# A transformer layer on 8 cores: weight units 6 and 7 load ahead of unit 5, one wait moved, and another order inside the attention gaps

## The chip, the cores and the metric

The kernel runs on all 8 cores of one Trainium2 chip. The metric is the device time of the slowest core in microseconds (us), as a median over runs.

## What is computed

One layer over 2048 tokens of width 1024: differential attention beside multi-scale pooling, a cross attention to 256 memory rows, and an MLP. All data are float32.

```python
def reference(x, mem, ...):
    h = _rmsnorm(x, norm_mix_pre)
    q, k, v, u = split(h @ w_in)                    # 512 columns each; rope on q and k
    s = q @ k.T * 64 ** -0.5                        # 4 heads x 2 components, causal
    p = softmax(s)
    o_attn = (p[:, :, 0] - lam * p[:, :, 1]) @ v    # then rmsnorm per head, subln_gain
    o_pool = _multiscale_pool(u, pool_w, pool_scale)
    x = x + _rmsnorm(concat([o_attn, o_pool]) @ w_out, norm_mix_post)
    cq = _rmsnorm(x, norm_cross_pre) @ w_cq         # 4 heads of 256
    ck, cv = split(_rmsnorm(mem, norm_mem) @ w_ckv)
    x = x + _rmsnorm((softmax(cq @ ck.T / 16) @ cv) @ w_co, norm_cross_post)
    z = square(relu(_rmsnorm(x, norm_mlp_pre) @ w_up)) @ w_down
    return x + _rmsnorm(z, norm_mlp_post)
```

## The kernel before

Every core computes the keys and values of all 16 token tiles and the queries of its own two tiles (rows r = 0 and r = 1), and then the rest of the layer for its own 256 tokens. A float32 product is made of three matmuls of high and low parts, so each operand is split first: ScalarE writes the high part, VectorE the low part. All weights after the projections come as 52 units of 1 MB: a DMA into one of the raw buffers, then ring_hi (L753) and ring_lo (L1250) in one of the ring's places; units 0 to 3 are "ck", 4 to 7 "mix" (the output projection of the attention stage). Unit 5 goes into a raw buffer that shares its place with exponentials of row 1, which is why it waits for the transposes of head 2; units 4, 6 and 7 use other buffers. From tile 8 on, the "gaps" between the projections of keys and values hold the attention of row 0: scores of one component, the transposes of the combined probabilities of the head before, and the product with the values. Semaphores alone order the engines, each of which runs its own instructions in order; DMAs are issued in order by SyncE.

```python
def raw_slot(j):                       # EARLY_RAWS = (3, 0, 1, 0, 1), RAWS = 3
    return EARLY_RAWS[j] if j < len(EARLY_RAWS) else j % RAWS

def gap_after(t, what):                # FIRST_GAP = 8
    g = 2 * (t - FIRST_GAP) - (1 if what == W_K else 0)
    if g < 0:
        return None, None, None
    h, c = g // 2, g % 2
    row = (h, 0, c) if h < HEADS else None
    moved = (h - 1, 0, c) if 1 <= h <= HEADS else None
    used = (h - 1, 0, 0) if c and 1 <= h <= HEADS else (h - 2, 0, 1) if not c and 2 <= h <= HEADS + 1 else None
    return row, moved, used
```

Of the kernel before, what the change touches and what calls it, by code (L numbers as in the profile page):

```python
# [27 lines left out]
TILES = S // P  # L28
# [46 lines left out]
def raw_slot(j):  # L75
    return EARLY_RAWS[j] if j < len(EARLY_RAWS) else j % RAWS
# [16 lines left out]
ROW = {row: i for i, row in enumerate(ROWS)}  # L93
# [16 lines left out]
def first_chunk(i):  # L110

    return sum(CHUNKS[r] for _, r, _ in ROWS[:i])


def chunk_before(at):

    return max((n for n in range(at) if CHUNK_BANK[n] == CHUNK_BANK[at]), default=None)


def combines_after(h, r, n):  # L120

    return h + 1 if r == 0 else HEADS + 2 * h + n // 2 + 1


def gap_after(t, what):
# [10 lines that stand above are left out]
# [44 lines left out]
def build(nc, a, out):  # L180
    with ExitStack() as stack:
# [3 lines left out]
        def sem(name):  # L185
            return stack.enter_context(nc.semaphore(name))
# [177 lines left out]
        x_hi_done, x_lo_done, v_copied = sem("x_hi_done"), sem("x_lo_done"), sem("v_copied")  # L364
# [42 lines left out]
        def k_bank(t):  # L407
            return (2, 0, 1, 3)[t] if t < TOGETHER else 5 if t == TILES - 1 else 0

        def v_bank(t):  # L410
            return 4 + t if t < TOGETHER else 4 if t == TILES - 1 else 1
# [30 lines left out]
        def e0(h, r):  # L442
            return (e0_a if r == 0 else e0_b)[h % 2]
# [4 lines left out]
        def aT(step):  # L448
            h, r, n = step
            return (aT_a if r == 0 else aT_b)[VS[step] % 2]  # L450

        with nc.Block() as block:

            @block.sync
            def _(sp):
# [70 lines left out]
                def unit_load(j):  # L526
                    if j == 0:
                        sp.wait_ge(k_mm, TILES)
                    elif j <= 2:
                        sp.wait_ge(v_mm, TILES)  # L530
                    elif j <= 4:
                        sp.wait_ge(ring_lo_done, j - 1)
                    elif j == 5:
                        sp.wait_ge(aT_mm, VS[2, 1, 3] + 1)
                    else:
                        sp.wait_ge(ring_lo_done, j - RAWS + 1)
                    sp.dma_start(raws[raw_slot(j)], a["stream"][j]).then_inc(raw_in[raw_slot(j)], 16)

                for j in range(5):
                    unit_load(j)  # L540
                sp.wait_ge(shift_done, len(ROWS))
                sp.dma_start(gain_mix_post, a["norm_mix_post"].partition_broadcast(P)).then_inc(post_gain_in, 16)
                for j in range(5, 8):
                    unit_load(j)
                sp.wait_ge(value_mm, len(VALUE_STEPS))
                sp.dma_start(gain_cross_post, a["norm_cross_post"].partition_broadcast(P)).then_inc(cross_gain_in, 16)
                for j in (8, 9):
# [431 lines left out]
            def _(dve):  # L979
# [100 lines left out]
                def row_max(row, ns=None):  # L1080

                    _, r, _ = row
                    i = ROW[row]
                    at, n_chunks = first_chunk(i), CHUNKS[r]
                    for n in ns or range(n_chunks):
                        dve.wait_ge(scores_mm, at + n + 1)
                        scores = ps[:, CHUNK_BANK[at + n]]
                        m = n - (n_chunks - 2)
                        if m < 0:
                            dve.tensor_reduce(chunk_max[:, i, n:n + 1], scores, AX.X, ALU.max).then_inc(chunk_maxed, 1)  # L1090
                        else:
                            dve.tensor_tensor_reduce(scores, scores, mask[:, m * BANK:(m + 1) * BANK], op0=ALU.add,
                                                     op1=ALU.max, scale=1.0, scalar=-3e38,
                                                     accum_out=chunk_max[:, i, n:n + 1]).then_inc(chunk_maxed, 1)
                    if n < n_chunks - 1:
                        return
                    dve.wait_ge(chunk_maxed, at + n_chunks)
                    dve.tensor_reduce(minus_max[:, i:i + 1], chunk_max[:, i, :n_chunks], AX.X, ALU.max, negate=True
                                      ).then_inc(shift_done, 1)
# [316 lines left out]
            def _(pe):  # L1416
# [91 lines left out]
                def scores(row, ns=None):  # L1508
                    h, r, c = row
                    i = ROW[row]  # L1510
                    for n in ns or range(CHUNKS[r]):
                        at = first_chunk(i) + n
                        bank, before = CHUNK_BANK[at], chunk_before(at)
                        if before is not None:
                            pe.wait_ge(exp_done, before + 1)
                        if i == ROW[0, 1, 0]:
                            pe.wait_ge(k_lo_done, 4 * n + 4)
                        if (i, bank) == (ROW[0, 1, 0], AT_BANK):
                            pe.wait_ge(spread_copied, 2)
                        if (i, bank) == (ROW[0, 1, 0], k_bank(TILES - 1)):  # L1520
                            pe.wait_ge(rope_done, len(ROTATIONS))
                        if (i, bank) == (ROW[0, 1, 1], O_BANK):
                            pe.wait_ge(o_copied, 1)
                        if (i, bank) == (ROW[0, 1, 1], v_bank(TILES - 2)):
                            pe.wait_ge(v_copied, TILES - 1)
                        keys = kst[:, 2 * h + c, 4 * n:4 * n + 4]
                        pe.matmul(ps[:, bank], q1[r][:, c, h], keys, start=True, stop=False)  # L1527
                        pe.matmul(ps[:, bank], q2[r][:, c, h], keys, start=False, stop=True).then_inc(scores_mm, 1)  # L1528

                def transpose(step):  # L1530
                    h, r, n = step
                    s = VS[step]
                    pe.wait_ge(combined, combines_after(h, r, n))
                    if s:
                        pe.wait_ge(aT_copied, s)
                    for j in range(4):
                        last = pe.transpose(ps[:, AT_BANK, j * P:(j + 1) * P], e0(h, r)[:, n, j * P:(j + 1) * P], ident[:])  # L1537
                    last.then_inc(aT_mm, 1)

                def values(step):  # L1540
                    h, r, n = step
                    pe.wait_ge(aT_copied, VS[step] + 1)
                    if r and n == 0:
                        pe.wait_ge(o_copied, h + 1)
                    block_ = ps[:, O_BANK, h * P:(h + 1) * P] if r == 0 else ps[:, O_BANK, :P]
                    for j in range(4):
                        last = pe.matmul(block_, aT(step)[:, j], v_all[:, 4 * n + j, h * VD:(h + 1) * VD],  # L1547
                                         start=(n == 0 and j == 0), stop=(n == CHUNKS[r] - 1 and j == 3))
                    last.then_inc(value_mm, 1)

                def gap(t, what):
                    row, moved, used = gap_after(t, what)
                    if used:
                        values(used)
                    if row:
                        scores(row)
                    if moved:
                        transpose(moved)


                pe.wait_ge(const_done, 1)
# [69 lines left out]
                def tall(kind, n, x_hi, x_lo, amid={}):  # L1631


                    hi, lo = unit(AT[kind, n], KD)
                    for i in range(2):
                        cols = slice(i * P, (i + 1) * P)
                        for k in range(KD):
                            if (i, k) in amid:
                                amid[i, k]()
                            last = product(pe, tall_bank(kind, n)[:, i * TOK:(i + 1) * TOK], hi[:, k, cols], lo[:, k, cols],  # L1640
                                           x_hi[:, k], x_lo[:, k], start=(k == 0), stop=(k == KD - 1))
                    last.then_inc(step_mm, 1)
# [50 lines left out]

                scores((0, 1, 1))
                pe.wait_ge(mT_lo_done, 2)
                pe.wait_ge(v_copied, TILES)
                tall("ck", 0, mT_hi, mT_lo, {(1, 0): lambda: scores((1, 1, 0), range(3))})
                for h in range(1, HEADS):
                    if h > 1:
# [233 lines left out]
```

## Time and profile before

| what | value |
|---|---|
| time before, median of 2 runs | 594.49 us (593.07 to 595.9) |
| the profiled execution's own time | 595.14 us |
| its span on the slowest core, core 0 | 593.3 us |
| spans of cores 1 to 7 | 589.3, 589.9, 590.2, 590.3, 589.8, 590.7, 590.2 us |
| busy on core 0: TensorE (PE) | 583.1 us (98%) |
| busy on core 0: VectorE (DVE) | 380.5 us (64%) |
| busy on core 0: ScalarE (ACT) | 309.5 us (52%) |
| PE on core 0 waited for VectorE's oT_lo | 2.0 us, once |
| PE on core 0 waited for ScalarE's v_all | 1.0 us, once |
| PE on core 0 waited for ScalarE's aT_b | 0.3 us, once |
| DMA, mean | 154 GB/s |

The profile is of one execution and shows the slowest core unless another is named. The time of the run is a little longer than the span of that core. A name like L157 is a line of the kernel; L157 to L159 are the three matmuls of a product, L1527 and L1528 the scores, L1537 the transposes and L1547 the product with the values. Times inside the trace count from the span's start.

### The profile page before, as it was taken

The numbers are of one execution on the slowest core, as the hardware profiler recorded it, in microseconds if no ns is written. First come the engines' busy times: TensorE is split into PE (matmuls) and PEld (weight loads), VectorE is DVE, ScalarE is ACT, GpSimd is POOL, SyncE is SP. The second block draws the span as 40 slices with busy tenths as digits, with TensorE's granted clock in tenths as the row PEclk, the third lists the DMA queues.
The fourth block names the chain that finished last, engine by engine and source line by source line (L and its number), as shares of the span: only waits on it lengthen the run. The fifth ranks groups of instructions, "written<-read, shape, count | busy, mean of one in ns | idle before, by whom it ended". The sixth has DMA issues, their size and how long they took to land.

```text
span 593.3 us, 8239 instructions; the slowest of 8 cores (589.3 to 593.3 us)
## 1 busy us (share of the span) xinstructions
PE 583.1 (98%) x3270; PEld 508.0 (86%) x3270; DVE 380.5 (64%) x554; ACT 309.5 (52%) x507; POOL 35.7 (6%) x83
## 2 busy tenths in 40 slices
PE   9999999999999999999999999999999999999996
PEld 8888988888888888799977999988888888888884
DVE  3686867556756448898656866656675655655634
ACT  4768634443655445777754755545554635435422
POOL 0012000100000000010002010000000000000001
PEclk9999999999999999999998999999999999999999
DMA  8995272232143221430397473441467365465301
GB/s 226 325 317 181 84 237 78 80 120 89 52 146 91 72 99 71 143 143 1 101 298 240 144 288 138 151 168 72 154 219 266 142 227 199 146 228 193 143 1 71
DMA packets 24726, 91.12 MB, mean 154 GB/s; under 512 B 6736, under 2 KB 7760, under 8 KB 17904
## 3 DMA queue, kind: packets, MB, share of 16 engines
q1 hardware_dynamic: 24688, 90.60, 45.0%
q8 instruction: 26, 0.43, 0.3%
q14 instruction: 12, 0.10, 0.1%
HBM read 89.54 MB, written 1.05 MB: 153 GB/s over the span
## 4 chain that ended last, share of the span: by engine, by line
PE 92%; DMA 3%; DVE 2%; ACT 2%; issue 0%; SPq 0%; DVEq 0%; POOLq 0%; POOL 0%; ACTq 0%
PE banks L157 22%; PE banks L159 22%; PE banks L158 22%; PE banks L1826 8%; PE banks L1822 5%; PE banks L1547 3%; DMA raws<-in_stream 3%; PE banks L1537 2%; PE banks L1527 1%; PE banks L1528 1%; PE banks L1496 1%; PE banks L1563 1%; PE banks L1820 1%; ACT ring_hi L753 1%; PE banks L1678 1%
## 5 line engine op out<-in xcount | busy, mean ns | idle before, releaser
L1250 DVE TENSOR_TENSOR ring_lo<-raws,ring_hi 128x2048 fp32r<-128x2048 f32 x52 | 117.8, 2290 | 35.8 <-ACT ring_hi L753 35.7
L753 ACT ACTIVATE ring_hi<-raws 128x2048 fp32r<-128x2048 f32 x52 | 98.0, 1915 | 8.9 <-DMA raws<-in_stream 6.8
L157 PE MATMUL banks<-w_lo,x_hi 128*128 128x512 f32 x192 | 76.4, 398 | 0.0
L159 PE MATMUL banks<-w_hi,x_lo 128*128 128x512 f32 x192 | 75.0, 390 | 0.0
L158 PE MATMUL banks<-w_hi,x_hi 128*128 128x512 f32 x192 | 74.8, 390 | 0.0
L1826 PE MATMUL banks<-hT,ring_hi 128*128 128x512 f32 x210 | 53.6, 393 | 0.0
L157 PE MATMUL banks<-ring_lo,act_hi 128*128 128x512 f32 x128 | 49.8, 389 | 0.0
L158 PE MATMUL banks<-ring_hi,act_hi 128*128 128x512 f32 x128 | 49.8, 389 | 0.0
L159 PE MATMUL banks<-ring_hi,act_lo 128*128 128x512 f32 x128 | 49.8, 389 | 0.0
L1826 PEld LDWEIGHTS banks<-hT,ring_hi 128*128 128x128 f32 x210 | 37.5, 189 | 6.5
L159 PEld LDWEIGHTS banks<-w_hi,x_lo 128*128 128x128 f32 x192 | 36.0, 188 | 7.8
L158 PEld LDWEIGHTS banks<-w_hi,x_hi 128*128 128x128 f32 x192 | 36.1, 188 | 7.0
L157 PEld LDWEIGHTS banks<-w_lo,x_hi 128*128 128x128 f32 x192 | 36.1, 188 | 7.0
L962 ACT ACTIVATE relu<-banks 128x512 f32<-128x512 f32 x15 | 9.0, 597 | 59.6 <-PE banks L1826 59.4
L685 ACT ACTIVATE kst<-banks 64x512 fp32r<-64x512 f32 x32 | 18.9, 591 | 30.8 <-PE banks L1496 30.5
L1822 PEld LDWEIGHTS banks<-hT,ring_lo 128*128 128x128 f32 x240 | 32.7, 190 | 2.3
L1035 DVE TENSOR_TENSOR kst<-banks,kst 64x512 fp32r<-64x512 f32 x32 | 22.0, 688 | 19.8 <-ACT kst L685 19.3
L1822 PE MATMUL banks<-hT,ring_lo 128*128 128x256 f32 x240 | 33.5, 282 | 0.0
L1397 DVE TENSOR_TENSOR up_sum<-relu,banks 128x512 f32<-128x512 f32 x15 | 10.3, 687 | 32.6 <-ACT relu L962 32.6
L667 ACT ACTIVATE v_all<-banks,rstd 128x512 f32<-128x512 f32 x16 | 10.7, 689 | 37.8 <-PE banks L159 27.8
L158 PEld LDWEIGHTS banks<-ring_hi,act_hi 128*128 128x128 f32 x128 | 24.0, 188 | 5.0
L157 PEld LDWEIGHTS banks<-ring_lo,act_hi 128*128 128x128 f32 x128 | 24.0, 188 | 5.0
(249 smaller groups left out, 1348.8 us busy)
## 6 DMA issues: line engine op xcount, KB each, us to landing
raws<-in_stream SPq DMA_DIRECT2D x52, 1024.0 KB, 6.3
x_raw<-in_xT SPq DMA_DIRECT2D x12, 512.0 KB, 5.1
x_row<-in_x SPq DMA_DIRECT2D x12, 512.0 KB, 5.5
keys_raw<-in_head SPq DMA_DIRECT2D x8, 512.0 KB, 10.9
keys_raw<-in_w_in SPq DMA_DIRECT2D x8, 512.0 KB, 8.7
first_rows<-in_first_rows SPq DMA_DIRECT2D x4, 576.0 KB, 13.7
v_raw<-in_w_in SPq DMA_DIRECT2D x4, 512.0 KB, 15.3
own_raw<-in_own_xT SPq DMA_DIRECT2D x4, 288.0 KB, 10.8
```

The costliest lines, as they stand in the source:

```text
L157: pe.matmul(out, w_hi, x_lo, start=start, stop=False)
L158: pe.matmul(out, w_hi, x_hi, start=False, stop=False)
L159: return pe.matmul(out, w_lo, x_hi, start=False, stop=stop)
L667: act.activation(v_all[:, t], ps[:, v_bank(t)], ACT.Copy, scale=rstd[:, stat:stat + 1]).then_inc(v_copied, 1)
L685: done = act.activation(kst[part, c:COMPS:2, t], by_block(ps[part, 2]), ACT.Copy)
L753: act.activation(ring_hi[ring_slot(j)], raws[raw_slot(j)], ACT.Copy).then_inc(ring_hi_done, 1)
L1035: done = dve.tensor_tensor(kst[other, c:COMPS:2, t], by_block(ps[part, 2]), f32(kst[part, c:COMPS:2, t]), ALU.subtract)
L1250: dve.tensor_tensor(ring_lo[ring_slot(j)], raws[raw_slot(j)], f32(ring_hi[ring_slot(j)]), ALU.subtract).then_inc(ring_lo_done, 1)
L1537: last = pe.transpose(ps[:, AT_BANK, j * P:(j + 1) * P], e0(h, r)[:, n, j * P:(j + 1) * P], ident[:])
L1547: last = pe.matmul(block_, aT(step)[:, j], v_all[:, 4 * n + j, h * VD:(h + 1) * VD], start=(n == 0 and j == 0), stop=(n == CHUNKS[r] - 1 a ...
L1822: pe.matmul(bank[:, :TOK], lo[:, k, cols], hT_hi[:, k], start=False, stop=False)
L1826: last = pe.matmul(bank, hi[:, k, cols], hT[:, k], start=False, stop=(k == KD - 1))
```

## The change

Three things change. SyncE issues the loads of units 6 and 7 directly behind that of unit 4, ahead of the post gain and of unit 5. TensorE no longer waits for tile 15's values ahead of the first "ck" product, but at the scores of row (1,1,0) that write the same PSUM bank; these come in the middle of that product. Inside a gap the order values, scores, transposes becomes values, transposes, scores.

```diff
@@ -536,12 +536,11 @@
-                for j in range(5):
+                for j in (0, 1, 2, 3, 4, 6, 7):
                     unit_load(j)
                 sp.wait_ge(shift_done, len(ROWS))
                 sp.dma_start(gain_mix_post, a["norm_mix_post"].partition_broadcast(P)).then_inc(post_gain_in, 16)
-                for j in range(5, 8):
-                    unit_load(j)
+                unit_load(5)
                 sp.wait_ge(value_mm, len(VALUE_STEPS))
                 sp.dma_start(gain_cross_post, a["norm_cross_post"].partition_broadcast(P)).then_inc(cross_gain_in, 16)
@@ -1521,6 +1520,8 @@
                         if (i, bank) == (ROW[0, 1, 1], O_BANK):
                             pe.wait_ge(o_copied, 1)
+                        if (i, bank) == (ROW[1, 1, 0], v_bank(TILES - 1)):
+                            pe.wait_ge(v_copied, TILES)
                         if (i, bank) == (ROW[0, 1, 1], v_bank(TILES - 2)):
                             pe.wait_ge(v_copied, TILES - 1)
@@ -1552,10 +1553,10 @@
                     row, moved, used = gap_after(t, what)
                     if used:
                         values(used)
+                    if moved:
+                        transpose(moved)
                     if row:
                         scores(row)
-                    if moved:
-                        transpose(moved)
@@ -1693,7 +1694,6 @@
                 scores((0, 1, 1))
                 pe.wait_ge(mT_lo_done, 2)
-                pe.wait_ge(v_copied, TILES)
                 tall("ck", 0, mT_hi, mT_lo, {(1, 0): lambda: scores((1, 1, 0), range(3))})
```

## Rows read from the trace of the kernel before

**Rows 1.** Chain of waits, core 0: start us, us, what.
```profile
291.98 15.03 DMA raws<-in_stream
...
311.26 1.21 DVE oT_lo L1292 x2
```

**Rows 2.** Window, core 0, then core 1: us, PE busy (count), clock, DMA share, GB/s.
```profile
300.00:320.00 20.00, 18.02 (x77) 0.91 0.93 306
...
300.00:320.00 20.00, 20.00 (x94) 1.00 0.89 279
```

**Rows 3.** Timeline, core 0: start us, us, engine, line, out<-in, count [idle before <-releaser].
```profile
164.49 1.28 DVE L1115 SCALAR_TENSOR_TENSOR keys_tail<-keys_tail,attention_small 128x1024 f32<-128x1024 f32 x1
...
167.66 0.60 PE L1537 MATMUL banks<-ident,keys_tail 128*128 128x128 f32 x4
...
238.32 2.28 DVE L1250 TENSOR_TENSOR ring_lo<-raws,ring_hi 128x2048 fp32r<-128x2048 f32 x1
240.37 0.69 ACT L667 ACTIVATE v_all<-banks,rstd 128x512 f32<-128x512 f32 x1
```

## The prediction

> TensorE bounds this kernel: it is busy for nearly all of the span, so the change can only win back the short stalls beside it, and what it delays hurts only where TensorE then waits.
>
> The largest stall is on core 0. Unit 5 is issued only after the transposes of (2,1,3), and units 6 and 7 are issued with it; the last of the three needs 15.03 us to land, and its split and then oT_lo, ending at 312.5 us, hold TensorE [rows 1]. Core 0 is idle there for 20.00 - 18.02 = 1.98 us, and its granted clock over the 20 us is 0.91, worth about another 1.8 us; core 1 is busy throughout at clock 1.00 [rows 2]. With units 6 and 7 gone ahead, the splits of 6 and 7 can follow that of 5 at once, oT_lo comes some 4 us sooner, and both losses go: about 3.8 us on core 0. The other cores hardly have this stall, though, and end at 589.3 to 590.7 us. So the slowest core falls from 593.3 only to about 590.7 us: 2.6 us of gain in the metric.
>
> The moved wait saves TensorE little: tile 15's values end at 241.06 us, but the weights that the same product needs, ring_lo of unit 0, end at 240.60 us, so of the 1.05 us idle about 0.4 us goes, on every core [rows 3].
>
> In the gaps nothing is removed. The combined probabilities end at 165.77 us and their transposes start at 167.66 us; ahead of the scores they would start about 1.0 us sooner, still after the combination [rows 3]. The scores come 0.45 us later, with a projection of over 5 us behind them: 0 us expected.
>
> Sum: 594.5 - 2.6 - 0.4 = 591.5 us.
>
> The strongest way to a slower time: in heads where VectorE runs later than in the gap shown, each early transpose waits 1 us, seven times, and the idle time lowers the clock as at 312 us, for 594.5 - 3.0 + 7 + 5 = 603.5 us, which is still within 2%.
>
> I predict 591.5 us, with a range of 589.2 to 593.8 us, and chances of 0.01 for faster by over 2%, 0.98 for within 2%, 0.01 for slower by over 2%.

## The result, and the profile after

The change makes the kernel slightly slower. The medians are over all runs, among them a few in which the cores of a die ran at a lower clock and took some per cent longer; the ratios leave these few out, so they are not quite the quotients of the medians.

| what | before | after |
|---|---|---|
| median of the runs | 594.27 us (29 runs) | 598.54 us (30 runs) |
| ratio after to before, 95% interval | | 1.0066 (1.0051 to 1.008) |
| span of the slowest core (profiled execution) | 593.3 us | 596.0 us |
| spans of the 8 cores, from core 0 | 589.3 to 593.3 us | 596.0, 592.5, 591.1, 595.6, 595.0, 589.7, 590.4, 595.5 us |
| longest wait of TensorE in the output projection, core 0 | 2.0 us, for oT_lo | 2.9 us, for o_n |
| the same on cores 1 to 7 | 0 to 0.3 us, for oT_lo | 2.1, 0.7, 3.4, 2.2, 0.6, 0.7, 3.9 us, for o_n |

What TensorE waits for on core 0 after the change (from the view of the waits: what waits, for whom, us in total, times, longest):

```profile
PE banks L1716 <- DVE o_n L1152: 2.9, 1, 2.9
PE banks L1564 <- POOL eps_c L566: 1.0, 1, 1.0
PE banks L157 <- DVE ring_lo L1249: 0.6, 1, 0.6
PE banks L1538 <- DVE keys_tail L1114: 0.5, 1, 0.5
PE banks L1538 <- ACT aT_b L692: 0.3, 1, 0.3
```

The wait for oT_lo is gone. In its place stands one for o_n, the attention output that the transposes at L1716 read, and it is there on all eight cores. The wait for tile 15's values (1.0 us before) has become one of 0.6 us for ring_lo, and the gaps have a new wait of 0.5 us. The wait for eps_c is at the kernel's start, before the change as well.

The window of [rows 2] after the change, core 0 and then core 1 (us, PE busy, clock, DMA share, GB/s):

```profile
300.00:320.00 20.00, 17.13 (x68) 0.83 0.44 137
...
300.00:320.00 20.00, 17.90 (x83) 1.00 0.70 241
```

Core 0 loses 2.87 us of idle time and, at a granted clock of 0.83, an estimated 20 x 0.17 = 3.4 us more. Without both it would end at about 596.0 - 6.3 = 589.7 us, just where core 5 (a wait of 0.6 us) ends. Core 1, without loss before, now idles 2.1 us.

What led to it, in the chain of waits of core 0 after the change (start, us, what), which answers to [rows 1]:

```profile
291.77 10.34 DMA raws<-in_stream
302.13 1.93 ACT ring_hi L752
304.08 0.62 DVE ring_lo L1249
304.70 1.59 issue
306.29 0.16 DVE attention_small L1141
...
306.72 0.56 POOL attention_small L590
307.30 0.36 DVE o_n L1152
307.71 1.97 PE banks L1716 x8
309.68 0.43 PE banks L157
```

The same split of unit 5 in the kernel before (timeline, core 0):

```profile
297.96 1.92 ACT L753 ACTIVATE ring_hi<-raws 128x2048 fp32r<-128x2048 f32 x1 [0.45 <-DMA raws<-in_stream]
```

So the ring_hi of unit 5 started at 297.96 us before and starts at 302.13 us now, 4.2 us later, though the load was issued only 0.6 us later. ScalarE splits unit 5 ahead of its copy of the last head's product, and VectorE computes ring_lo of unit 5 ahead of that head's norm. The 1.59 us called "issue" lie inside the 2.29 us that this ring_lo takes. So o_n, which has nothing to do with unit 5, comes behind it on both engines.

What changed on the way to unit 5 is seen in the timeline of SyncE's issues, core 0, before (start, us, engine, line, what) and then after:

```profile
286.37 0.33 SPq L542 DMA_DIRECT2D mask_then_gain<-in_norm_mix_post  x1
291.13 1.28 SPq L537 DMA_DIRECT2D raws<-in_stream  x3
```

```profile
274.56 15.36 SPq L537 DMA_DIRECT2D raws<-in_stream  x2
289.96 0.43 SPq L542 DMA_DIRECT2D mask_then_gain<-in_norm_mix_post  x1
291.77 0.33 SPq L537 DMA_DIRECT2D raws<-in_stream  x1
```

Unit 6 left at 274.56 us, but unit 7 goes into the raw buffer of unit 4 and could go only when unit 4 had been split, at 289.6 us. SyncE issues in order, so the post gain stood behind unit 7 and left at 289.96 us instead of 286.37 us, and unit 5 followed 1.8 us behind it.

### The profile page after: what moved, and what is told of

It reads as the page before. It is cut to its first block, busy times and chain, and to the rows that moved or that the text cites. A ratio compares the mean times of both kernels' runs of the same rounds, so it can differ in the third digit from the quotient of the medians.

```text
span 596.0 us, 8240 instructions; the slowest of 8 cores (589.7 to 596.0 us)
## 1 busy us (share of the span) xinstructions
PE 584.8 (98%) x3270; PEld 510.1 (86%) x3270; DVE 380.0 (64%) x554; ACT 308.8 (52%) x507; POOL 34.7 (6%) x83
## 4 chain that ended last, share of the span: by engine, by line
PE 92%; DVE 4%; DMA 2%; ACT 1%; issue 1%; POOL 0%; DVEq 0%; POOLq 0%; ACTq 0%
PE banks L157 22%; PE banks L159 22%; PE banks L158 22%; PE banks L1826 8%; PE banks L1822 5%; PE banks L1548 3%; DMA raws<-in_stream 2%; PE banks L1538 2%; PE banks L1529 1%; PE banks L1528 1%; PE banks L1564 1%; PE banks L1495 1%; PE banks L1820 1%; PE banks L1679 1%; DVE banks L1091 1%
```

## The experiments

The first four kernels ran on one chip (before: 594.0 us), the fifth on a chip with a lower granted clock (before: 601.64 us), the sixth on a chip where before took 594.28 us. The times are medians, and the ratios are to the kernel before on the same chip. In the edits, "load" stands for `unit_load`, and the post gain is the broadcast of `norm_mix_post`, 512 KB.

### The new order of the loads alone

```diff
 kernel before
-for j in range(5): load(j);  post gain;  for j in (5, 6, 7): load(j)
+for j in (0, 1, 2, 3, 4, 6, 7): load(j);  post gain;  load(5)
```

> The kernel before with the new order of the loads alone. Theory A (the loads are the cause): unit 5 lands behind unit 7 and the post gain, its ring_hi starts at 299 to 303 us instead of about 298 us, the product of the last head reaches o_n late, and TensorE waits for o_n (the transposes of o_n) 0.6 to 4 us on every core: 597.5 to 599.5 us, about 1.007 of before. Rival B (the order inside the gaps is the cause): no more than before, 592 to 594.5 us.

Measured: 598.46 us, ratio 1.0077 (1.0062 to 1.0093). Two of the waits of TensorE on core 6, the slowest:

```profile
PE banks L1715 <- DVE o_n L1152: 4.4, 1, 4.4
PE banks L157 <- ACT v_all L666: 1.0, 1, 1.0
```

Every core waits for o_n, 0.4 to 4.4 us, a little more spread than expected. The new order of the loads accounts for the whole slowdown; rival B falls.

### The gaps and the moved wait alone

```diff
 changed kernel
-for j in (0, 1, 2, 3, 4, 6, 7): load(j);  post gain;  load(5)
+for j in range(5): load(j);  post gain;  for j in (5, 6, 7): load(j)
```

> The changed kernel with the old order of the loads, so that only the gaps and the moved wait are new. Theory A: no wait for o_n; the early transposes cost 0.5 us once and the moved wait gives back 0.45 us, so the time equals that of before within 0.2%: 593.5 to 595 us. Rival B: about 598.5 us, 1.007 of before.

Measured: 594.93 us, ratio 1.0023 (1.0006 to 1.0041). There is no wait for o_n on any core. On core 2, the slowest at 593.2 us:

```profile
PE banks L157 <- DVE oT_lo L1292: 2.5, 1, 2.5
PE banks L157 <- DVE ring_lo L1250: 0.6, 1, 0.6
PE banks L1539 <- DVE keys_tail L1115: 0.5, 1, 0.5
```

The old wait for oT_lo is back, on five cores (0.2 to 2.5 us) and longest on core 2; in the trace of before it was on three and longest on core 0. The median is inside what theory A expected, the ratio a little over its 0.2%. The two terms seen in the trace (0.5 us more, 0.4 us less) don't explain 0.2%; where that small rest comes from is left open. It does not add to the slowdown of the change: the loads alone gave 1.0077, the whole change 1.0066.

### The last head ahead of the split of unit 5

```diff
 changed kernel, ScalarE
-for j in (5, 6, 7): split(j);  (o_copy(3) behind split(5))
+o_copy(3);  for j in (5, 6, 7): split(j)
 changed kernel, VectorE
-for n in (4, 5): o_mean_square(n); o_gain(n); low(n + 1)
-low(7)
+for n in (4, 5): o_mean_square(n); o_gain(n)
+for j in (5, 6, 7): low(j)
```

> The changed kernel, but ScalarE copies the last head's product ahead of the split of unit 5, and VectorE norms that head ahead of its part of the split. Theory A (unit 5's late landing reaches TensorE only because the last head's norm stands behind its split on both engines): o_n is ready near 301 us, the wait for it is gone, and TensorE waits at most 1 to 2 us for ring_lo of unit 5 on the cores where it lands last: 592 to 595.5 us. Rival C (the late weights themselves hold TensorE, whatever stands behind the split): the wait moves whole to the product of unit 5 and the time stays at 597.5 to 599 us.

Measured: 594.68 us, ratio 1.0009 (0.9995 to 1.0022). Unit 5's ring_hi still started late, at 299.3 to 303.6 us, and no core waited for o_n. On core 4, the slowest at 593.0 us, the wait for ring_lo holds both that of unit 0 (0.6 us) and that of unit 5 (2.5 us):

```profile
PE banks L157 <- DVE ring_lo L1248: 3.1, 2, 2.5
```

So TensorE waited at most 2.5 us for the late weights (theory A had said 1 to 2 us) and on two cores not at all; most of the loss came through o_n's place behind them in the order of the engines. Rival C falls as the main path, but not to nothing: the next kernel, where unit 5 is not late at all, takes 592.5 us on the same chip, 2.2 us less.

### Unit 7 behind unit 5

```diff
 changed kernel
-for j in (0, 1, 2, 3, 4, 6, 7): load(j);  post gain;  load(5)
+for j in (0, 1, 2, 3, 4, 6): load(j);  post gain;  for j in (5, 7): load(j)
```

> The changed kernel with unit 7 issued behind unit 5, unit 6 still ahead of the post gain. Theory A (unit 7 and the gain, which waits behind unit 7 in SyncE's order, are what unit 5 queues behind): the gain is issued near 286.5 us again, unit 5 lands within about 6 us of its issue, its ring_hi starts near 298 us, no wait for o_n, and core 0's wait for oT_lo of before is gone or under 1 us as well: 590 to 594 us. Rival D (the early unit 6, or the gap order, is at fault): still 597 to 599 us.

Measured: 592.5 us, ratio 0.9973 (0.9963 to 0.9983), faster than before. All cores end between 589.7 and 590.9 us, and none waits for o_n or oT_lo. The waits of core 0, complete but for the 1.0 us at the start:

```profile
PE banks L157 <- DVE ring_lo L1250: 0.6, 1, 0.6
PE banks L1539 <- DVE keys_tail L1115: 0.5, 1, 0.5
PE banks L1539 <- ACT aT_b L693: 0.3, 1, 0.3
```

Its issues, core 0, with the gain early again:

```profile
286.66 0.33 SPq L542 DMA_DIRECT2D mask_then_gain<-in_norm_mix_post  x1
291.43 0.80 SPq L537 DMA_DIRECT2D raws<-in_stream  x2
```

The early unit 6 does no harm. What harms is unit 7, or the gain behind it, in front of unit 5.

### The gain first, then unit 7, then unit 5

```diff
 changed kernel
-for j in (0, 1, 2, 3, 4, 6, 7): load(j);  post gain;  load(5)
+for j in (0, 1, 2, 3, 4, 6): load(j);  post gain;  for j in (7, 5): load(j)
```

> The changed kernel with the post gain issued ahead of unit 7 (so it no longer waits for unit 4's split), unit 7 still ahead of unit 5. In the changed kernel both stand in front of unit 5; with unit 7 behind unit 5, neither did any harm. If unit 7 is what unit 5 queues behind: 1 MB in front of it, its ring_hi starts at 299.5 to 302 us in the profile, TensorE waits 0.5 to 3 us for o_n on most cores, 595.5 to 598.5 us. If the late gain is: the gain has landed by about 291 us, the ring_hi of unit 5 starts near 298 us, there is no wait for o_n, 592 to 593.5 us.

Measured: 599.82 us against 601.64 us, ratio 0.9978 (0.9963 to 0.9993). The gain landed 3.5 to 4.6 us after its issue, so ahead of the issue of unit 5. The wait for o_n was 0.4 us on one core, 0.2 us on another and absent on six. Unit 7 alone in front of unit 5 thus hardly costs time. The absolute times expected were for the other chip; what decides here is the ratio and the waits. On this chip the granted clock is lower in other stretches of the kernel too (0.94 over the first 100 us of the slowest core), so a comparison with the other chip is weaker than one within it.

### The gain behind unit 5

```diff
 changed kernel
-for j in (0, 1, 2, 3, 4, 6, 7): load(j);  post gain;  load(5)
+for j in (0, 1, 2, 3, 4, 6, 7, 5): load(j);  post gain
```

> The changed kernel with the post gain issued behind unit 5, so that unit 7 is the only transfer between unit 4's split and unit 5, and the gain follows. If the gain in front of unit 5 is what delays it (its own landing then also had unit 7 in its way): unit 5's ring_hi starts within 8 us of its issue on most cores, the wait for o_n is at most 1 us, and the ratio to before is 0.996 to 1.000 (592 to 594 us on the chip of the first four). If it is not the gain's place but that unit 7, the gain and unit 5 are all in flight together: unit 5's ring_hi again starts 8 to 12 us after its issue, the waits for o_n are 0.6 to 4 us and the ratio is 1.004 to 1.008.

Measured: 594.04 us, ratio 0.9987 (0.9969 to 1.0004). Two cores waited for o_n, 0.9 and 0.6 us; the others did not. The gain now took 7.7 to 10.2 us to land, and TensorE had no wait for it. Core 7 in this kernel, and then in the changed kernel (window, us, TensorE's clock, DMA share, GB/s):

```profile
295.00:297.00 2.00, 1.00 0.93 266
```

```profile
295.00:297.00 2.00, 1.00 0.91 135
```

On this core the transfers of these 2 us move half the bytes when the gain is in front of unit 5. But it is not so on every core: the same window has 209 to 375 GB/s with the gain behind and 135 to 365 GB/s with it in front, less with it in front on cores 0 to 3 and 7, more on cores 4, 5 and 6. So this pair alone shows nothing of what a broadcast costs.

The time from unit 5's issue to the start of its ring_hi, over the eight cores, from the timelines (where ScalarE was not ready sooner, the time is an upper bound of the landing):

| in front of unit 5 | issue to ring_hi | wait for o_n |
|---|---|---|
| nothing recent (before) | 6.3 to 6.9 us | none |
| nothing recent (gaps and moved wait alone) | 6.3 to 7.5 us | none |
| nothing recent, unit 7 behind | 6.3 to 7.3 us | none |
| unit 7, the gain early (other chip) | 7.1 to 7.9 us | 0 to 0.4 us |
| unit 7, the gain behind | 6.9 to 8.4 us | 0 to 0.9 us |
| unit 7 and the gain (the change) | 8.1 to 11.4 us | 0.6 to 3.9 us |
| unit 7 and the gain (loads alone) | 7.8 to 11.9 us | 0.4 to 4.4 us |
| unit 7 and the gain (last head ahead of the split) | 8.3 to 12.1 us | none |

No kernel had the gain directly in front of unit 5 without unit 7, so what the gain alone would cost there is not measured.

## Why the prediction was wrong

The prediction said 591.5 us, 3 us less than before. Measured were 598.54 us against 594.27 us, a ratio of 1.0066 (1.0051 to 1.008).

**The main cause.** Weight unit 5 reaches ScalarE late, because the new issue order puts unit 7 and, above all, the 512 KB broadcast of the post gain directly in front of it. From the issue of unit 5 to the start of its split passed 6.3 to 6.9 us before and 8.1 to 11.4 us after. The norm of the last attention head stands behind that split in the order of both ScalarE and VectorE, so TensorE waits for it: 0.6 to 3.9 us over the eight cores. On four of them the granted clock from 300 to 320 us is 0.83 or 0.91 as well, against 1.00 on the others. With the new order of the loads alone the kernel took 598.46 us, ratio 1.0077; with everything but that order 594.93 us, ratio 1.0023 (1.0006 to 1.0041); with unit 7 issued behind unit 5, and so the gain early again, it took 592.5 us, ratio 0.9973.

**The step that failed.** The prediction reasoned that "with units 6 and 7 gone ahead, the splits of 6 and 7 can follow that of 5 at once". It took for granted that unit 5 itself would land as before, and so put nothing on what stands behind its split. It checked the condition under which unit 5 goes, which did not change, but not what would stand in the queue just before it. Unit 7 uses the raw buffer of unit 4 and waits until that has been split (289.6 us on core 0), so "ahead" meant only 2.2 us ahead of unit 5. SyncE issues in order, so the gain, formerly issued at 286.37 us and landed about 1 us ahead of unit 5's issue on that core, left at 289.96 us (core 0, after; start, us, engine, line, what, count):

```profile
274.56 15.36 SPq L537 DMA_DIRECT2D raws<-in_stream  x2
289.96 0.43 SPq L542 DMA_DIRECT2D mask_then_gain<-in_norm_mix_post  x1
291.77 0.33 SPq L537 DMA_DIRECT2D raws<-in_stream  x1
```

The first line is the pair of units 6 and 7 on core 0: 15.36 us from the first issue to the end of the second. The third is unit 5, which took 10.34 us to land. The Trainium skill, in "DMA: Bandwidth & Descriptors", section "Queues, rings and completion order", says that a transfer engine takes up the descriptors of one ring in ring order. The trace agrees with that as far as landings show it: the gain landed 7.8 us after its issue, at about 297.8 us, and unit 5, issued last of unit 7, the gain and unit 5, landed last, at 302.1 us.

**The gain matters more than unit 7.** With unit 7 still ahead, but the gain put behind unit 5, the time from issue to split was 6.9 to 8.4 us, TensorE waited at most 0.9 us and the ratio was 0.9987 (0.9969 to 1.0004). With the gain first, then unit 7, then unit 5, on another chip, the ratio was 0.9978 (0.9963 to 0.9993). Averaged over the eight cores, unit 5's split began 6.6 us after its issue before, 7.5 us with unit 7 alone in front and the gain behind, and 9.6 us with both in front: about 1 us for unit 7 and 2 us more for the gain. The gain's bytes are enough for that: at the 228 to 316 GB/s that the transfers of the changed kernel moved between 291 and 299 us on the eight cores, 512 KB take an estimated 1.7 to 2.3 us. The gain directly in front of unit 5 without unit 7 was not tried.

**Why a late weight costs so much.** Mostly not through the weight. When the last head's copy and norm were put ahead of the split of unit 5 on both engines, unit 5 was as late as in the changed kernel (its split began at 299.3 to 303.6 us), but the kernel took 594.68 us, ratio 1.0009 (0.9995 to 1.0022). TensorE then waited 0 to 2.5 us for the weight itself. Of the 6.0 us between the new load order alone (598.46 us) and the kernel in which unit 5 is not late (592.5 us, same chip), about 3.8 us thus came through the norm behind the split, and about 2.2 us remained.

**What was right.** The stall for oT_lo, the low part of the transposed attention output, is gone on core 0, and its removal pays once unit 5 is left undisturbed: with unit 7 behind unit 5 no core has it, all end within 589.7 to 590.9 us, and the time is 0.27% (1.6 us) under before. The prediction had 2.6 us for this; the nearest measured pair, the changed kernel with the old load order (594.93 us) and with unit 7 alone put behind unit 5 (592.5 us), differs by 2.4 us. That the other cores would hold the gain down was right in kind.

**The moved wait** was forecast to free about 0.4 us. TensorE waited 1.0 us for the values before and 0.6 us for ring_lo of unit 0 now, on every core: right.

**The gaps** (the new order values, transposes, scores) were forecast to cost 0 us, and as the worst case seven waits of 1 us with a lower clock. There is exactly one wait, of 0.53 us, where an early transpose meets a combination that ends at 151.85 us (core 0, after):

```profile
150.57 1.28 DVE L1114 SCALAR_TENSOR_TENSOR keys_tail<-keys_tail,attention_small 128x1024 f32<-128x1024 f32 x1
...
151.91 0.66 PE L1538 MATMUL banks<-ident,keys_tail 128*128 128x128 f32 x4 [0.53 <-DVE keys_tail L1114]
```

In the kernel before, the same transposes started only 0.3 us behind their combination (151.75 and 151.47 us). The prediction looked at one later gap, where the combination had ended 1.9 us ahead of the transposes, and took it for all. In the trace the error is about as large as the gain of the moved wait. The two together, with the old load order, measured 594.93 us against 594.0 us, ratio 1.0023 (1.0006 to 1.0041); that small rest stays unexplained. The strongest way to a slower time was thus sought in the wrong place: the change slowed the kernel at the loads.

**The clock.** The prediction put 1.8 us on the clock's fall behind a 2 us stall. That fall is in the trace: behind the stall the matmuls start 0.43 us apart for about 3 us, instead of 0.23 us. But it does not follow every such stall, as the last section shows.

## What to carry to other kernels

When a load is moved forward in an in-order issuing queue, look at its own condition: until that holds, everything behind it waits, and then all go out together, so a transfer that was spread out becomes a burst in front of the one that is urgent. For each transfer that was not moved, ask what now stands within a few microseconds in front of it. And look at what comes behind its consumer in the order of the engines: here a late weight cost TensorE time mostly through the norm that stood behind its split, and either moving that norm or keeping the load clear undid the loss.

## What was not expected of the hardware

- The post gain, 512 KB broadcast to 128 partitions, landed 3.5 to 4.7 us after its issue when no unit went just ahead of it (four kernels, all cores), and 6.3 to 10.2 us behind a unit of 1 MB issued 0.4 us ahead of it (four kernels, all cores).
- The granted clock does not follow the length of a stall in these traces. In the window from 300 to 320 us it was 0.91 behind waits of 1.9, 2.0, 2.2, 3.4 and 3.9 us and 0.83 behind waits of 2.9 and 4.4 us, but 1.00 behind waits of 2.1, 2.5 and 3.7 us. When it fell, matmuls started 0.43 us apart instead of 0.23 us for a stretch, about what the lower of the two levels (1.2 and 2.4 GHz) gives. A term for the clock is thus a chance for one core. But the slowest of eight cores counts: in every execution of the changed kernel on record some core had a mean clock of 0.995 or less over the kernel, mostly 0.992, while with unit 7 behind unit 5 the lowest was 0.996 to 0.998 in eight of nine.
